# A second search over 64 candidates in place of 112 in the routing stage, and the first half's pick by differences

## The chip, the cores and the metric

The kernel runs on one core of a Trainium2 chip. The time is device microseconds of one execution. Before the change it is 5573.85 us (median of 3 runs, 5572.99 to 5580.89). The core has five engines that run their own queues of instructions and wait for each other through semaphores: TensorE (PE, with its weight loads as PEld), VectorE (DVE), ScalarE (ACT), GpSimd (POOL) and SyncE (SP), which issues DMAs.

## The reference, cut to what matters

An encoder block (a Mamba-2 branch, differential attention, and a mixture of 16384 single-neuron experts) is applied to 1280 tokens of width 1024. The change is in the choice of the experts. For each token and each of 8 heads, a query is scored against two sets of 128 keys. The 16 best of each set are kept, the 256 pair sums are searched again for the 16 best, and each of these names an expert by its two keys:

```python
s_top, i_top = lax.top_k(s, K)                      # K = 16, s: (tokens, 8 heads, 2 halves, 128 keys)
cand = (s_top[:, :, 0, :, None] + s_top[:, :, 1, None, :]).reshape(tb, PEER_HEADS, K * K)
cand_idx = (i_top[:, :, 0, :, None] * PEER_N_KEYS + i_top[:, :, 1, None, :]).reshape(tb, PEER_HEADS, K * K)
best, pos = lax.top_k(cand, K)
expert = jnp.take_along_axis(cand_idx, pos, axis=-1)
gate = jax.nn.softmax(best, axis=-1)
```

## The kernel before, in words

The program is a row of stages with a barrier of all engines between two of them (`end_stage`): projection, Mamba, attention, mixing, `route`, `spread_gates`, `experts`. The change lies in `route`, which runs over 10 blocks of 128 tokens (TB = 10); a token is a partition.

In a block TensorE forms the queries (L1760) and the scores of 16 rows (8 heads by 2 halves) of 128 keys (L1770, `r_psc`, in PSUM). VectorE finds the 16 best of each row with the helper `top16`: MAX8 gives the 8 largest of a row (L1832), FIND_INDEX8 their positions (L1837), MATCH_REPLACE8 a copy in which they are struck out (L1838), a second MAX8 the next 8 (L1843), a second FIND_INDEX8 their positions (L1847); each is one instruction per row. Since both halves are sorted, a pair (a, b) of ranks can only be among the 16 best sums if (a+1)(b+1) is at most 16. So the candidates (L1856, `r_cand`) are not all 256 pairs: 4 rows of 16 and 12 rows of 4, 112 a head. `top16` searches these 8 rows of 112. Then the found position is taken apart into a rank in each half, `r_posf0` and `r_posf1` (L1873 to L1885), and each rank is compared with 0 to 15 into a mask of 128 slots by 16 (L1888, `r_hit0` and `r_hit1`), the second half first.

GpSimd multiplies a mask by the 16 keys of its head (L1720), adds the 16 columns by four halvings (L1726 three times, L1730 for the last), and so has the key number of each slot (`r_pick`). It does the second half first and then the first. `marked[j]` releases GpSimd for half j, `folded[j]` orders its own steps, `pick_done[j]` reports the pick.

The gates: VectorE subtracts the largest sum (L1878), ScalarE takes the exponential (L1742), and in the next block, behind the first 16 MAX8, VectorE forms the sum, the reciprocal and the product (`finish`, L1801, L1803, L1808; L1806 as well in three blocks). TensorE transposes the two picks and the gates (`turn`, L1778), and ScalarE copies them out (L1744). After the last block one DMA stores the result and the next stage begins.

The order on each engine is the written order of the code. `step` and `settle` are VectorE's waits for its own earlier instruction; `beat` is a memset of one column behind such a wait.

Of the kernel before, what the change touches and what calls it, by code (L numbers as in the profile page):

```python
# [21 lines left out]
U32 = mybir.dt.uint32  # L22
ALU = mybir.AluOpType
# [3 lines left out]
P = 128  # L27
# [15 lines left out]
KEYS, TOPK, PHEADS = 128, 16, 8  # L43
# [1610 lines left out]
def route(nc, c, xn, w_q, keys, routed, xn2_feat, expert_tok, gate_tok):  # L1654

    SLOTS, WIDE, NARROW = PHEADS * TOPK, 4, 4
    assert (WIDE + 1) * (NARROW + 1) > TOPK
    SPLIT = WIDE * TOPK  # L1660
    CANDS = SPLIT + (TOPK - WIDE) * NARROW
    with ExitStack() as ctx:
        sb = lambda n, s, d=F32: ctx.enter_context(nc.sbuf_tensor(n, s, d))
        ps = lambda n, s: ctx.enter_context(nc.psum_tensor(n, s, F32))
# [6 lines left out]
        topi = sb("r_topi", [P, 16, TOPK], U32)  # L1671
        topf = sb("r_topf", [P, 16, TOPK])
# [1 line left out]
        ccut = sb("r_ccut", [P, PHEADS, CANDS])  # L1674
        best = sb("r_best", [P, PHEADS, TOPK])
        pos = sb("r_pos", [P, PHEADS, TOPK], U32)
        posi = [sb(f"r_posi{j}", [P, SLOTS], U32) for j in range(4)]
        posf = [sb(f"r_posf{j}", [P, SLOTS]) for j in range(3)]
        rank = sb("r_rank", [P, TOPK])
        hit = [sb(f"r_hit{j}", [P, SLOTS, TOPK]) for j in range(2)]  # L1680
        pick = [sb(f"r_pick{j}", [P, SLOTS]) for j in range(2)]
        gate = sb("r_gate", [P, PHEADS, TOPK])
# [2 lines left out]
        out = sb("r_out", [P, 3, T])  # L1685
# [6 lines left out]
        dve_q, dve_f, pos_done, gate_done = (sem(f"r_{n}") for n in ("dve_q", "dve_f", "pos_done", "gate_done"))  # L1692
        marked, folded, pick_done = ([sem(f"r_{n}{j}") for j in range(2)] for n in ("marked", "folded", "pick_done"))
        shift_done, exp_done, turned, kept, stored = (sem(f"r_{n}") for n in ("shift_done", "exp_done", "turned", "kept", "stored"))

        with nc.Block() as block:
# [12 lines left out]

            @block.gpsimd  # L1710
            def _(pool):
                pool.iota(rank[:], pattern=[[1, TOPK]], base=0, channel_multiplier=0,
                          allow_small_or_imprecise_dtypes=True).then_inc(rank_done, 1)
                pool.wait_ge(rank_done, 1)
                with pool.Fori(0, TB) as n:

                    for j, rows in ((1, slice(8, 16)), (0, slice(0, 8))):
                        pool.wait_ge(marked[j], n + 1)
                        h4 = hit[j].rearrange("p (h s) r -> p h s r", h=PHEADS)
                        nc.gpsimd.tensor_tensor(h4, h4, topf[:, rows, :].unsqueeze(2).broadcast_to([P, PHEADS, TOPK, TOPK]),  # L1720
                                                ALU.mult).then_inc(folded[j], 1)
                        for fold in range(4):
                            width = TOPK >> (fold + 1)
                            pool.wait_ge(folded[j], 4 * n + fold + 1)
                            if width > 1:
                                nc.gpsimd.tensor_tensor(hit[j][:, :, 0:width], hit[j][:, :, 0:width], hit[j][:, :, width:2 * width],  # L1726
                                                        ALU.add).then_inc(folded[j], 1)
                            else:
                                pool.wait_ge(turned, n)
                                nc.gpsimd.tensor_tensor(pick[j][:].unsqueeze(2), hit[j][:, :, 0:1], hit[j][:, :, 1:2],  # L1730
                                                        ALU.add).then_inc(pick_done[j], 1)
# [62 lines left out]
            def _(dve):  # L1794
# [16 lines left out]
                def block_of(n, more):  # L1811

                    links, beats = [0], [0]

                    def beat():
                        beats[0] += 1
                        return nc.vector.memset(pace[:, beats[0] - 1:beats[0]], 0.0)

                    def step(ins):
                        ins.then_inc(dve_q, 1)  # L1820
                        links[0] += 1

                    def settle():


                        dve.wait_ge(dve_q, n * PER + links[0])
                        beat()

                    def top16(rows, val, idx, src, cut_, after_max, after_first):

                        for j in range(rows):
                            ins = nc.vector.max(val[:, j, 0:8], src[:, j, :])  # L1832
                        step(ins)
                        after_max()
                        settle()
                        for j in range(rows):
                            nc.vector.max_index(idx[:, j, 0:8], val[:, j, 0:8], src[:, j, :])  # L1837
                            ins = nc.vector.match_replace(cut_[:, j, :], val[:, j, 0:8], src[:, j, :], -3e38)  # L1838
                        step(ins)
                        settle()  # L1840
                        after_first()
                        for j in range(rows):
                            ins = nc.vector.max(val[:, j, 8:16], cut_[:, j, :])  # L1843
                        step(ins)
                        settle()
                        for j in range(rows):
                            ins = nc.vector.max_index(idx[:, j, 8:16], val[:, j, 8:16], cut_[:, j, :])  # L1847
                        step(ins)

                    dve.wait_ge(sc_done, n + 1)  # L1850
                    if more:
                        dve.wait_ge(dve_q, n * PER)
                    beat()
                    top16(16, top, topi, psc, cut, lambda: finish(n - 1) if more else None, lambda: beat().then_inc(sc_read, 1))
                    for a0, an, at, bn in ((0, WIDE, 0, TOPK), (WIDE, TOPK - WIDE, SPLIT, NARROW)):
                        nc.vector.tensor_tensor(cand[:, :, at:at + an * bn].rearrange("p h (a b) -> p h a b", a=an),  # L1856
                                                top[:, 0:8, a0:a0 + an].unsqueeze(3).broadcast_to([P, PHEADS, an, bn]),
                                                top[:, 8:16, 0:bn].unsqueeze(2).broadcast_to([P, PHEADS, an, bn]), ALU.add)
                    dve.wait_ge(dve_q, n * PER + links[0])
                    for j in range(2):  # L1860
                        dve.wait_ge(pick_done[j], n)
                    if isinstance(n, int) and 1 <= n <= GB:
                        nc.vector.scalar_tensor_tensor(out=expert_tok[:, n - 1, :], in0=pick[1][:], scalar=float(KEYS), in1=pick[0][:],
                                                       op0=ALU.mult, op1=ALU.add)
                    step(nc.vector.tensor_copy(topf[:], topi[:]))
                    settle()
                    top16(PHEADS, best, pos, cand, ccut, lambda: None, lambda: None)
                    settle()

                    posr = pos.rearrange("p h s -> p (h s)")  # L1870
                    for j, (by, op) in enumerate(((4, ALU.logical_shift_right), (2, ALU.logical_shift_right),
                                                  (3, ALU.bitwise_and), (12, ALU.bitwise_and))):
                        ins = nc.vector.tensor_scalar(posi[j][:], posr, by, None, op)  # L1873
                    step(ins)
                    step(nc.vector.tensor_copy(posf[2][:], posr))

                    dve.wait_ge(turned, n)
                    nc.vector.tensor_tensor(gate[:], best[:], best[:, :, 0:1].broadcast_to([P, PHEADS, TOPK]),  # L1878
                                            ALU.subtract).then_inc(shift_done, 1)
                    settle()  # L1880
                    nc.vector.scalar_tensor_tensor(out=posf[0][:], in0=posi[1][:], scalar=-12.0, in1=posi[0][:], op0=ALU.add, op1=ALU.max)
                    step(nc.vector.scalar_tensor_tensor(out=posf[1][:], in0=posf[2][:], scalar=float(SPLIT), in1=posi[3][:],
                                                        op0=ALU.is_lt, op1=ALU.mult))
                    settle()
                    nc.vector.tensor_tensor(posf[1][:], posf[1][:], posi[2][:], ALU.add).then_inc(pos_done, 1)  # L1885
                    dve.wait_ge(pos_done, n + 1)
                    for j in (1, 0):
                        nc.vector.tensor_tensor(hit[j][:], rank[:].unsqueeze(1).broadcast_to([P, SLOTS, TOPK]),  # L1888
                                                posf[j][:].unsqueeze(2).broadcast_to([P, SLOTS, TOPK]), ALU.is_equal).then_inc(marked[j], 1)
                    assert links[0] == PER, links  # L1890

                block_of(0, False)
# [708 lines left out]
```

## Time and profile before

| what | value |
|---|---|
| median of 3 runs | 5573.85 us |
| profiled execution | 5575.44 us, span 5573.9 us |
| busy: PE, DVE, ACT, POOL | 4870.0, 3702.3, 1552.7, 2674.9 us |
| `route`, from the first weights' load to the store | about 2328.6 to 2749.7 us |
| `spread_gates` | to about 3060 us |
| `experts` | from there to the end |

A stretch of the span is read by the busy time of each engine in it; an engine that is busy for nearly all of a stretch makes its length, unless its instructions only look long because they wait for something inside. A row of the order of time gives the start, the duration, the engine, the line and the operation with its tiles; of several like instructions in a row only one row is shown, with their count, and its duration is that of all of them. VectorE's next instruction may start before the previous one's recorded end, so the cost of an instruction in a row is the distance between two starts.

### The profile page before, as it was taken

To read this page: it belongs to the slowest core of one execution; us is meant where nothing else is said; L and a number is where in the kernel's file an instruction comes from. 1 tells how busy PE (TensorE), PEld (TensorE's weight loads), DVE (VectorE), ACT (ScalarE), POOL (GpSimd) and SP (SyncE) were. 2 spreads that over 40 slices of the span, in tenths; PEclk is the share of its full clock that TensorE was granted. 3 is DMA by queue.
4 is the path that set the end of the run, shared out by engine and by line. 5 is a ranking of instruction groups with operands and counts; after the bars stand their busy time and mean duration, and the time that the engine had idled before them with its cause. 6 is when DMAs were issued, how large, how long until landed. Compare 5 with 4: busy or idle time off the path is not lost. (4 is left out here: it accounts for less than half of the span.)

```text
span 5573.9 us, 71302 instructions
## 1 busy us (share of the span) xinstructions
PE 4870.0 (87%) x24196; PEld 3922.8 (70%) x24196; DVE 3702.3 (66%) x7002; ACT 1552.7 (28%) x2712; POOL 2674.9 (48%) x1888
## 2 busy tenths in 40 slices
PE   7999995554899699854297799999999999999999
PEld 6888884443344386554286688888888888888888
DVE  2000003776588422299797788888888888888888
ACT  3111101553577421100196222222222221212221
POOL 4222210553255110045576566666666666666664
PEclk9999997777899899977698899999999999999999
DMA  3222212001311232300068876767767777677676
GB/s 127 85 85 84 81 52 65 23 28 50 112 64 57 108 137 80 114 0 0 24 197 231 295 242 234 252 237 244 244 234 247 249 243 245 234 248 240 234 250 215
DMA packets 350547, 862.58 MB, mean 155 GB/s; under 512 B 27048, under 2 KB 161992, under 8 KB 350152
## 3 DMA queue, kind: packets, MB, share of 16 engines
q1 hardware_dynamic: 228880, 413.49, 22.9%
q0 software_dynamic: 120992, 446.13, 22.9%
q10 hardware_dynamic: 576, 1.84, 0.1%
q8 instruction: 38, 0.62, 0.0%
q14 instruction: 61, 0.50, 0.0%
HBM read 733.33 MB, written 126.71 MB: 154 GB/s over the span
## 5 line engine op out<-in xcount | busy, mean ns | idle before, releaser
L2291 PE MATMUL e_ph<-e_x,e_u 128*128 128x512 f32 (+1 forms) x6144 | 1380.8, 363 | 52.1 <-DVE e_x L2356 52.1
L2291 PEld LDWEIGHTS e_ph<-e_x,e_u 128*128 128x128 f32 x6144 | 1127.6, 188 | 220.6 <-issue 42.5
L2313 PE MATMUL e_po<-e_v,e_w 128*128 128x512 f32 x4608 | 1185.1, 393 | 12.9 <-POOL e_v L2249 11.0
L2313 PEld LDWEIGHTS e_po<-e_v,e_w 128*128 128x128 f32 x4608 | 859.7, 188 | 163.4 <-POOL e_v L2249 11.3
L310 PE MATMUL proj_acc<-xn,w_tile 128*128 128x512 f32 x3600 | 705.8, 358 | 3.7 <-POOL xn L350 3.7
L310 PEld LDWEIGHTS proj_acc<-xn,w_tile 128*128 128x128 f32 x3600 | 598.9, 188 | 110.7 <-POOL xn L350 4.1
L2206 ACT ACTIVATE e_act<-e_ph 128x512 f32<-128x512 f32 (+1 forms) x256 | 139.6, 545 | 1817.7 <-PE e_ph L2291 1817.7
L2388 DVE TENSOR_TENSOR e_acc<-e_acc,e_po 128x512 f32<-128x512 f32 x768 | 516.5, 679 | 172.7 <-PE e_po L2313 172.7
L2405 DVE SCALAR_TENSOR_TENSOR e_tok<-e_row,e_slot,e_tok 128x1024 f32<-128x1024 f32 x384 | 586.4, 1540 | 2.5 <-DMA e_tok<-h_tok_dram 2.5
L2244 POOL TENSOR_TENSOR e_u<-e_u_raw,e_u 128x1024 fp32r<-128x1024 f32 x128 | 380.4, 2972 | 426.0 <-ACT e_u L2189 426.0
L2394 DVE SCALAR_TENSOR_TENSOR e_row<-e_row,e_tok 128x1024 f32<-128x1024 f32 x384 | 571.1, 1493 | 5.6 <-DMA e_row<-in_u_rows,expert_tok 5.6
L2258 POOL DMA_INDIRECT e_row<-in_v_exp,expert_tok x384 | 444.4, 1157 | 219.1 <-DVE e_tok L2405 138.4
L2258 POOL DMA_INDIRECT e_row<-in_u_rows,expert_tok x384 | 446.9, 1164 | 211.3 <-DVE e_row L2394 132.3
L288 DVE COPY proj_out<-proj_acc 128x1280 f32<-128x1280 f32 x25 | 37.3, 1492 | 672.2 <-PE proj_acc L310 672.2
L2377 DVE TENSOR_TENSOR e_w<-e_act,e_w 128x512 fp32r<-128x512 f32 (+1 forms) x256 | 432.6, 1690 | 5.0 <-ACT e_w L2213 5.0
L344 POOL TENSOR_TENSOR w_tile<-w_raw,w_tile 128x1024 fp32r<-128x1024 f32 x50 | 120.3, 2405 | 524.1 <-ACT w_tile L192 524.1
L2249 POOL TENSOR_TENSOR e_v<-e_v_raw,e_v 128x1024 fp32r<-128x1024 f32 x128 | 327.8, 2561 | 59.3 <-ACT e_v L2193 59.3
L1072 POOL TENSOR_SCALAR ex<-ex,sm 128x640 f32<-128x640 f32 (+1 forms) x80 | 196.0, 2450 | 184.7 <-DVE sm L1348 184.7
L2015 PE MATMUL g_acc<-g_second,g_first 128*128 128x128 f32 x1792 | 253.0, 289 | 27.4 <-DVE g_second L2001 26.4
L2015 PEld LDWEIGHTS g_acc<-g_second,g_first 128*128 128x128 f32 x1792 | 218.6, 193 | 62.0 <-DVE g_second L2001 42.7
L1560 PE MATMUL mx_acc<-mx_src,mx_w 128*128 128x512 f32 (+1 forms) x1152 | 232.8, 363 | 27.8 <-DVE mx_src L1605 24.2
L1560 PEld LDWEIGHTS mx_acc<-mx_src,mx_w 128*128 128x128 f32 x1152 | 194.5, 191 | 66.0 <-issue 16.9
(307 smaller groups left out, 6696.2 us busy)
## 6 DMA issues: line engine op xcount, KB each, us to landing
e_u_raw<-in_u_exp SPq DMA_DIRECT2D x128, 512.0 KB
e_v_raw<-in_v_exp SPq DMA_DIRECT2D x128, 512.0 KB, 3.4
gates_dram<-g_out SPq DMA_DIRECT2D x7, 8192.0 KB, 30.4
e_g<-gates_dram SPq DMA_DIRECT2D x128, 448.0 KB, 3.6
feat_dram<-proj_out POOLq DMA_DIRECT2D x50, 640.0 KB, 5.7
w_raw<-in_w_feat SPq DMA_DIRECT2D x50, 512.0 KB, 4.7
raw<-feat_dram SPq DMA_DIRECT2D x32, 640.0 KB, 5.2
mx_gate<-feat_dram SPq DMA_DIRECT2D x16, 640.0 KB, 4.1
```

The costliest lines, as they stand in the source:

```text
L310: last = nc.tensor.matmul(acc[b][:, s, 0:tn], w[b][p][:, k, :], xn[q][:, k, t0:t0 + tn], start=(k == 0 and i == 0), stop=(k == DC - 1 and ...
L1560: last = nc.tensor.matmul(acc[b][:, s, 0:tn], w[b][p][:, k, :], src[q][:, k, t0:t0 + tn], start=(k == 0 and i == 0), stop=(k == DC - 1 and ...
L2015: last = nc.tensor.matmul(acc[p][:, j, :], first[p][:, j, :], second[p][:, j, :], start=True, stop=True)
L2244: nc.gpsimd.tensor_tensor(whole(u[b][1]), u_raw[:], whole(u[b][0]).bitcast(F32), ALU.subtract).then_inc(u_lo, 1)
L2249: nc.gpsimd.tensor_tensor(lo[:], v_raw[:], hi[:].bitcast(F32), ALU.subtract).then_inc(v_lo, 1)
L2258: pool.indirect_dma_start(out=row[r % RB][:], out_offset=None, in_=u_rows if r < TOK_ROWS else v_rows, in_offset=bass.IndirectOffsetOnAxis ...
L2291: ins = nc.tensor.matmul(ph[q % 2][:, 0:tn], u[b][j][:, kk, :], xs[m][:, kk, t0:t0 + tn], start=(i == 0), stop=(i == 3 * DC - 1))
L2313: ins = nc.tensor.matmul(out, w[b][j][:, blk * P:(blk + 1) * P], v[2 * odd + b][m][:, half * HALF:(half + 1) * HALF], start=(n == 0 and (f ...
L2377: nc.vector.tensor_tensor(w[b][1][:, t0:t0 + tn], act_h[:, t0:t0 + tn], w[b][0][:, t0:t0 + tn].bitcast(F32), ALU.subtract).then_inc(w_lo, 1)
L2388: nc.vector.tensor_tensor(a, a, po[ring(t) % ORING][:], ALU.add).then_inc(o_added, 1)
L2394: nc.vector.scalar_tensor_tensor(out=row[m][:], in0=row[m][:], scalar=1.0, in1=tok[:, m % GB, :], op0=ALU.mult, op1=ALU.mult, accum_out=do ...
L2405: nc.vector.scalar_tensor_tensor(out=tok[:, m % GB, :], in0=row[m][:], scalar=slot[:, bass.ds(2 * RB * (p - TURN) + r, 1)], in1=tok[:, m % ...
```

## The change

The candidates are cut to 64 a head in four runs (`RUNS`): rank 0 of the first half with 16 ranks of the second, ranks 1 to 3 with 8, ranks 4 to 7 with 4, ranks 8 to 15 with 1. They start at positions 0, 16, 40 and 56.

The first half's key is found in another way. `r_begins` holds the position at which each of the 16 rows of candidates begins. A mask of 16 columns (L1886) marks every row that begins at or before the found position. In place of the first half's keys, `r_topf` now holds the first key and then the differences of neighbouring keys, so that the masked sum is the key itself. This comparison needs only the position as a float, and stands before the arithmetic for the second half. That takes the position modulo 8 or 4, by three products with a comparison each (L1889) and two maxima (L1893, L1895), and then the comparison with the rank (L1897). GpSimd takes the first half first and then the second.

```diff
--- before.py
+++ after.py
@@ -1655,10 +1655,10 @@
 
 
 
-    SLOTS, WIDE, NARROW = PHEADS * TOPK, 4, 4
-    assert (WIDE + 1) * (NARROW + 1) > TOPK
-    SPLIT = WIDE * TOPK
-    CANDS = SPLIT + (TOPK - WIDE) * NARROW
+    SLOTS = PHEADS * TOPK
+    RUNS = ((0, 1, 0, 16), (1, 3, 16, 8), (4, 4, 40, 4), (8, 8, 56, 1))
+    CANDS = 64
+    assert all((a0 + 1) * (bn + 1) > TOPK for a0, _, _, bn in RUNS) and TOPK == 16
     with ExitStack() as ctx:
         sb = lambda n, s, d=F32: ctx.enter_context(nc.sbuf_tensor(n, s, d))
         ps = lambda n, s: ctx.enter_context(nc.psum_tensor(n, s, F32))
@@ -1674,9 +1674,9 @@
         ccut = sb("r_ccut", [P, PHEADS, CANDS])
         best = sb("r_best", [P, PHEADS, TOPK])
         pos = sb("r_pos", [P, PHEADS, TOPK], U32)
-        posi = [sb(f"r_posi{j}", [P, SLOTS], U32) for j in range(4)]
-        posf = [sb(f"r_posf{j}", [P, SLOTS]) for j in range(3)]
-        rank = sb("r_rank", [P, TOPK])
+        posi = [sb(f"r_posi{j}", [P, SLOTS], U32) for j in range(2)]
+        posf = [sb(f"r_posf{j}", [P, SLOTS]) for j in range(4)]
+        rank, begins = sb("r_rank", [P, TOPK]), sb("r_begins", [P, TOPK])
         hit = [sb(f"r_hit{j}", [P, SLOTS, TOPK]) for j in range(2)]
         pick = [sb(f"r_pick{j}", [P, SLOTS]) for j in range(2)]
         gate = sb("r_gate", [P, PHEADS, TOPK])
@@ -1709,12 +1709,15 @@
 
             @block.gpsimd
             def _(pool):
+                for a0, an, at, bn in RUNS:
+                    pool.iota(begins[:, a0:a0 + an], pattern=[[bn, an]], base=at, channel_multiplier=0,
+                              allow_small_or_imprecise_dtypes=True)
                 pool.iota(rank[:], pattern=[[1, TOPK]], base=0, channel_multiplier=0,
                           allow_small_or_imprecise_dtypes=True).then_inc(rank_done, 1)
                 pool.wait_ge(rank_done, 1)
                 with pool.Fori(0, TB) as n:
 
-                    for j, rows in ((1, slice(8, 16)), (0, slice(0, 8))):
+                    for j, rows in ((0, slice(0, 8)), (1, slice(8, 16))):
                         pool.wait_ge(marked[j], n + 1)
                         h4 = hit[j].rearrange("p (h s) r -> p h s r", h=PHEADS)
                         nc.gpsimd.tensor_tensor(h4, h4, topf[:, rows, :].unsqueeze(2).broadcast_to([P, PHEADS, TOPK, TOPK]),
@@ -1852,7 +1855,7 @@
                         dve.wait_ge(dve_q, n * PER)
                     beat()
                     top16(16, top, topi, psc, cut, lambda: finish(n - 1) if more else None, lambda: beat().then_inc(sc_read, 1))
-                    for a0, an, at, bn in ((0, WIDE, 0, TOPK), (WIDE, TOPK - WIDE, SPLIT, NARROW)):
+                    for a0, an, at, bn in RUNS:
                         nc.vector.tensor_tensor(cand[:, :, at:at + an * bn].rearrange("p h (a b) -> p h a b", a=an),
                                                 top[:, 0:8, a0:a0 + an].unsqueeze(3).broadcast_to([P, PHEADS, an, bn]),
                                                 top[:, 8:16, 0:bn].unsqueeze(2).broadcast_to([P, PHEADS, an, bn]), ALU.add)
@@ -1862,31 +1865,37 @@
                     if isinstance(n, int) and 1 <= n <= GB:
                         nc.vector.scalar_tensor_tensor(out=expert_tok[:, n - 1, :], in0=pick[1][:], scalar=float(KEYS), in1=pick[0][:],
                                                        op0=ALU.mult, op1=ALU.add)
-                    step(nc.vector.tensor_copy(topf[:], topi[:]))
+                    nc.vector.tensor_copy(topf[:, 8:16, :], topi[:, 8:16, :])
+                    nc.vector.tensor_copy(topf[:, 0:8, 0:1], topi[:, 0:8, 0:1])
+                    step(nc.vector.scalar_tensor_tensor(out=topf[:, 0:8, 1:TOPK], in0=topi[:, 0:8, 1:TOPK], scalar=1.0,
+                                                        in1=topi[:, 0:8, 0:TOPK - 1], op0=ALU.mult, op1=ALU.subtract))
                     settle()
                     top16(PHEADS, best, pos, cand, ccut, lambda: None, lambda: None)
                     settle()
 
                     posr = pos.rearrange("p h s -> p (h s)")
-                    for j, (by, op) in enumerate(((4, ALU.logical_shift_right), (2, ALU.logical_shift_right),
-                                                  (3, ALU.bitwise_and), (12, ALU.bitwise_and))):
-                        ins = nc.vector.tensor_scalar(posi[j][:], posr, by, None, op)
-                    step(ins)
-                    step(nc.vector.tensor_copy(posf[2][:], posr))
+                    for j, by in enumerate((7, 3)):
+                        nc.vector.tensor_scalar(posi[j][:], posr, by, None, ALU.bitwise_and)
+                    step(nc.vector.tensor_copy(posf[0][:], posr))
+
 
                     dve.wait_ge(turned, n)
                     nc.vector.tensor_tensor(gate[:], best[:], best[:, :, 0:1].broadcast_to([P, PHEADS, TOPK]),
                                             ALU.subtract).then_inc(shift_done, 1)
                     settle()
-                    nc.vector.scalar_tensor_tensor(out=posf[0][:], in0=posi[1][:], scalar=-12.0, in1=posi[0][:], op0=ALU.add, op1=ALU.max)
-                    step(nc.vector.scalar_tensor_tensor(out=posf[1][:], in0=posf[2][:], scalar=float(SPLIT), in1=posi[3][:],
-                                                        op0=ALU.is_lt, op1=ALU.mult))
+                    nc.vector.tensor_tensor(hit[0][:], begins[:].unsqueeze(1).broadcast_to([P, SLOTS, TOPK]),
+                                            posf[0][:].unsqueeze(2).broadcast_to([P, SLOTS, TOPK]), ALU.is_le).then_inc(marked[0], 1)
+                    for j, (below, of) in enumerate(((16, posf[0]), (40, posi[0]), (56, posi[1]))):
+                        ins = nc.vector.scalar_tensor_tensor(out=posf[1 + j][:], in0=posf[0][:], scalar=float(below), in1=of[:],
+                                                             op0=ALU.is_lt, op1=ALU.mult)
+                    step(ins)
                     settle()
-                    nc.vector.tensor_tensor(posf[1][:], posf[1][:], posi[2][:], ALU.add).then_inc(pos_done, 1)
+                    step(nc.vector.tensor_tensor(posf[1][:], posf[1][:], posf[2][:], ALU.max))
+                    settle()
+                    nc.vector.tensor_tensor(posf[1][:], posf[1][:], posf[3][:], ALU.max).then_inc(pos_done, 1)
                     dve.wait_ge(pos_done, n + 1)
-                    for j in (1, 0):
-                        nc.vector.tensor_tensor(hit[j][:], rank[:].unsqueeze(1).broadcast_to([P, SLOTS, TOPK]),
-                                                posf[j][:].unsqueeze(2).broadcast_to([P, SLOTS, TOPK]), ALU.is_equal).then_inc(marked[j], 1)
+                    nc.vector.tensor_tensor(hit[1][:], rank[:].unsqueeze(1).broadcast_to([P, SLOTS, TOPK]),
+                                            posf[1][:].unsqueeze(2).broadcast_to([P, SLOTS, TOPK]), ALU.is_equal).then_inc(marked[1], 1)
                     assert links[0] == PER, links
 
                 block_of(0, False)
```

VectorE, from the candidate sums (`r_cand`) over the keys as floats (`r_topf`) to the second search, before:

```order
L1856 TENSOR_TENSOR r_cand<-r_top 128x8x64
L1856 TENSOR_TENSOR r_cand<-r_top 128x8x48
L1865 CAST r_topf<-r_topi 128x256
L1817 MEMSET r_pace 128x1
L1832 MAX r_best<-r_cand 128x8 x8
```

and now, with the lines of the new kernel:

```order
L1859 TENSOR_TENSOR r_cand<-r_top 128x8x16
L1859 TENSOR_TENSOR r_cand<-r_top 128x8x24
L1859 TENSOR_TENSOR r_cand<-r_top 128x8x16
L1859 TENSOR_TENSOR r_cand<-r_top 128x8x8
L1868 CAST r_topf<-r_topi 128x128
L1869 CAST r_topf<-r_topi 128x8
L1870 SCALAR_TENSOR_TENSOR r_topf<-r_topi 128x8x15
L1820 MEMSET r_pace 128x1
L1835 MAX r_best<-r_cand 128x8 x8
```

Two sums have become four, and one cast has become two casts and a difference (L1870).

VectorE, from the last search of a block to the next block's first, before (`r_posi` and `r_posf` are the positions taken apart, `r_hit` the masks, `r_gate` the gates, `r_pace` the memsets behind a wait):

```order
L1817 MEMSET r_pace 128x1
L1873 TENSOR_SCALAR r_posi<-r_pos 128x128 x4
L1875 CAST r_posf<-r_pos 128x128
L1878 TENSOR_TENSOR r_gate<-r_best 128x128
L1817 MEMSET r_pace 128x1
L1881 SCALAR_TENSOR_TENSOR r_posf<-r_posi 128x128
L1882 SCALAR_TENSOR_TENSOR r_posf<-r_posf,r_posi 128x128
L1817 MEMSET r_pace 128x1
L1885 TENSOR_TENSOR r_posf<-r_posf,r_posi 128x128
L1888 TENSOR_TENSOR r_hit<-r_rank,r_posf 128x2048 x2
L1817 MEMSET r_pace 128x1
L1832 MAX r_top<-r_psc 128x8 x16
```

and now:

```order
L1883 TENSOR_TENSOR r_gate<-r_best 128x128
L1820 MEMSET r_pace 128x1
L1886 TENSOR_TENSOR r_hit<-r_begins,r_posf 128x2048
L1889 SCALAR_TENSOR_TENSOR r_posf<-r_posf 128x128
L1889 SCALAR_TENSOR_TENSOR r_posf<-r_posf,r_posi 128x128 x2
L1820 MEMSET r_pace 128x1
L1893 TENSOR_TENSOR r_posf<-r_posf 128x128
L1820 MEMSET r_pace 128x1
L1895 TENSOR_TENSOR r_posf<-r_posf 128x128
L1897 TENSOR_TENSOR r_hit<-r_rank,r_posf 128x2048
L1820 MEMSET r_pace 128x1
L1835 MAX r_top<-r_psc 128x8 x16
```

The two comparisons into `r_hit` stood together at the end. Now the first stands behind the gate subtraction, and three products and two maxima follow it before the second.

## Rows read from the trace of the kernel before

**Rows 1.** Busy time by stretch (PE, PEld, DVE, ACT, POOL; PEclk, DMA share, GB/s).

```profile
2355.80:2729.30 373.50, 173.87 (x1467) 166.61 (x1467) 368.91 (x2214) 28.28 (x37) 183.55 (x91) 0.71 0.01 2
2729.30:2748.00 18.70, 0.04 (x1) 0.04 (x1) 4.45 (x4) 0.00 (x0) 17.98 (x10) 0.50 0.00 0
```

**Rows 2.** Waits of that stretch: who waited for whom, total us, times, longest.

```profile
DVE r_top L1832 <- PE r_psc L1770: 28.4, 1, 28.4
POOL r_hit L1720 <- DVE r_hit L1888: 211.3, 10, 61.1
```

**Rows 3.** Order of time, one block: start us, us, engine, line, operation.

```profile
2563.13 1.13 DVE L1856 TENSOR_TENSOR r_cand<-r_top 128x512 f32<-128x512 f32 x2
2564.18 0.28 DVE L1865 CAST r_topf<-r_topi 128x256 f32<-128x256 uint32 x1
2564.51 0.27 DVE L1832 MAX8 r_best<-r_cand 128x8 f32<-128x112 f32 x1
...
2574.28 0.22 DVE L1875 CAST r_posf<-r_pos 128x128 f32<-128x128 uint32 x1
2574.41 0.28 DVE L1878 TENSOR_TENSOR r_gate<-r_best 128x128 f32<-128x128 f32 x1
2574.62 0.28 DVE L1881 SCALAR_TENSOR_TENSOR r_posf<-r_posi 128x128 f32<-128x128 uint32 x1
...
2574.82 0.28 DVE L1882 SCALAR_TENSOR_TENSOR r_posf<-r_posf,r_posi 128x128 f32<-128x128 f32 x1
2575.15 0.29 DVE L1885 TENSOR_TENSOR r_posf<-r_posf,r_posi 128x128 f32<-128x128 f32 x1
...
2575.47 4.49 DVE L1888 TENSOR_TENSOR r_hit<-r_rank,r_posf 128x2048 f32<-128x2048 f32 x2
2577.84 6.51 POOL L1720 TENSOR_TENSOR r_hit<-r_hit,r_topf 128x2048 f32<-128x2048 f32 x1 [16.59 <-DVE r_hit L1888]
2579.89 0.30 DVE L1832 MAX8 r_top<-r_psc 128x8 f32<-128x128 f32 x1
...
2583.61 0.89 DVE L1808 TENSOR_TENSOR r_gate<-r_gate,r_gsum 128x128 f32<-128x128 f32 x1
```

**Rows 4.** Order of time, the last block and the tail.

```profile
2723.76 0.28 DVE L1878 TENSOR_TENSOR r_gate<-r_best 128x128 f32<-128x128 f32 x1
...
2727.20 6.47 POOL L1720 TENSOR_TENSOR r_hit<-r_hit,r_topf 128x2048 f32<-128x2048 f32 x1 [16.60 <-DVE r_hit L1888]
...
2729.79 4.03 DVE L1808 TENSOR_TENSOR r_gate<-r_gate,r_gsum 128x128 f32<-128x128 f32 x1
...
2738.52 4.49 POOL L1720 TENSOR_TENSOR r_hit<-r_hit,r_topf 128x2048 f32<-128x2048 f32 x1
...
2747.51 0.40 POOL L1730 TENSOR_TENSOR r_pick<-r_hit 128x128 f32<-128x128 f32 x1
```

**Rows 5.** Order of time, a place in the expert stage, VectorE and GpSimd.

```profile
4005.61 0.56 DVE L2370 TENSOR_TENSOR e_act<-e_act,e_g 128x384 f32<-128x384 f32 x1 [0.19 <-ACT e_act L2206]
4006.09 1.22 DVE L2394 SCALAR_TENSOR_TENSOR e_row<-e_row,e_tok 128x1024 f32<-128x1024 f32 x1
4006.60 2.96 POOL L2244 TENSOR_TENSOR e_u<-e_u_raw,e_u 128x1024 fp32r<-128x1024 f32 x1 [3.47 <-ACT e_u L2189]
...
4007.23 2.75 DVE L2377 TENSOR_TENSOR e_w<-e_act,e_w 128x384 fp32r<-128x384 f32 x1
```

**Rows 6.** VectorE groups by shape: xcount | busy us, mean ns | idle before.

```profile
L1847 DVE FIND_INDEX8 r_topi<-r_top,r_cut 128x8 uint32<-128x128 f32 x160 | 41.9, 284 | 0.0
...
L1843 DVE MAX8 r_top<-r_cut 128x8 f32<-128x128 f32 x160 | 31.9, 278 | 0.5
...
L1847 DVE FIND_INDEX8 r_pos<-r_best,r_ccut 128x8 uint32<-128x112 f32 x80 | 19.8, 269 | 0.0
...
L1843 DVE MAX8 r_best<-r_ccut 128x8 f32<-128x112 f32 x80 | 15.0, 260 | 0.4
```

**Rows 7.** Order of time, GpSimd at the stage's start.

```profile
2328.67 0.14 POOL L1712 IOTA r_rank<- 128x16 f32 x1 [31.92 <-POOLq L87]
```

## The prediction

> **What bounds the kernel now.** I read the time by stage first, then the waits inside the routing stage, then its instructions in order of time. The chain that ended last says little here: it only reaches back into the final expert stage, which TensorE fills. The change touches one stage, `route`, and the stages follow each other behind a barrier, so what matters is which engine makes this stage long. In the window from the first top-16 instruction to the last comparison VectorE is busy 368.91 of 373.50 us, TensorE 173.87 and GpSimd 183.55; after it come 18.70 us in which GpSimd alone works (17.98 busy) [rows 1]. In the waits of that window VectorE has one, 28.4 us, for the first scores, and that lies ahead of its first instruction; GpSimd waits 211.3 us in all for VectorE's comparisons [rows 2]. So the stage is ten blocks of VectorE work in a row, plus a tail in which GpSimd works off the last block's two comparisons. A microsecond more or less on VectorE in a block counts in full, ten times. TensorE and ScalarE are off this path.
>
> One block in order of time [rows 3]: two candidate sums start at 2563.13, the cast of the keys at 2564.18, the second search at 2564.51 and runs for some 9 us, the gate subtraction starts at 2574.41, the position arithmetic follows, the two comparisons (L1888, 4.49 us for the pair) start at 2575.47, and the next block's first MAX8 runs from 2579.89.
>
> The important thing in rows 3 and 4 is not a semaphore wait. GpSimd's multiply (L1720) takes 6.51 us where VectorE's second comparison runs at its start, and 4.49 us where it runs alone [rows 3, 4]: it starts at 2577.84, and 2579.96, the end of the pair, plus 4.49 is within 0.1 of its end. In the other direction VectorE's gate scaling (L1808, 128x128) takes 0.89 us in the block and 4.03 us in the tail, where it starts at 2729.79 and ends at 2733.82, 0.15 us after the multiply's end at 2733.67 [rows 3, 4]. MAX8 beside the same multiply is not held up. So a GpSimd tensor_tensor and a VectorE instruction that reads two SBUF tensors exclude each other, each for its whole length. And who gets in when both want it: in the expert stage GpSimd's L2244 comes at 4006.60 during one such VectorE instruction (4006.09 to 4007.31), and VectorE's next one, L2377, issued with no gap at 4007.23, takes 2.75 us against 0.56 for a two-tensor product of the same size just before, ending 0.42 us after GpSimd's end at 4009.56 [rows 5]. The waiting GpSimd instruction thus goes in at the seam between two back-to-back VectorE ones.
>
> The Trainium skill states this in "SBUF — State Buffer", section "Who interferes with whom": a VectorE instruction with two SBUF inputs contends with a GpSimd instruction that reads SBUF, and whichever issues first holds the shared pair for the whole instruction while the other blocks. By that rule the change sets six VectorE instructions against GpSimd's chain, and the sum below comes to +58 us; without it they would cost their own length, and the sum would be about -21. The trace agrees with the rule (4.03 us for a 128x128 product).
>
> **The change, part by part, for one block.**
> - Second search over 64 candidates in place of 112: 16 MAX8, 16 FIND_INDEX8 and 8 MATCH_REPLACE8. For 16 elements more (112 to 128) MAX8 goes from 260 to 278 ns and FIND_INDEX8 from 269 to 284 ns [rows 6], some 1.0 ns an element. 48 elements fewer are 45 to 54 ns an instruction; 40 of them, with the replacement taken like the others, 1.8 to 2.2 us. No row shows a search of 64, so the saving might be as little as nothing (a fixed length) and as much as 2.5. I take 2.0, from the slope.
> - Candidate sums: two instructions over 896 elements now take 1.05 us from the first's start to the cast's [rows 3]. Four over 512 elements, at about 1.0 ns an element and 0.1 us each, take 0.9. Saving 0.2 (0 to 0.3).
> - Keys: the cast is followed 0.33 us later by the search [rows 3]. Now a cast of 128 (0.13 until the next starts, as 2574.28 to 2574.41), a tiny one (0.1) and a two-tensor difference with its wait (0.33, as 2574.82 to 2575.15). Cost 0.2. GpSimd is idle at this point, so nothing blocks the difference.
> - Position words: two fewer one-source instructions at 0.13: saving 0.3.
> - Sum so far: -2.3 us.
> - Position arithmetic: one more masked product (0.21, from 2574.62 to 2574.82) and one more maximum with its wait (0.33): +0.54, if nothing blocks them.
> - The move: the first comparison is now issued right behind the gate subtraction and releases GpSimd at once. Behind it on VectorE stand three masked products, two maxima and the second comparison, all reading two SBUF tensors. Behind GpSimd's multiply stand its three folds and the pick of the first half, each waiting only for its predecessor. Now both queues run against each other.
>
> What that costs: I follow the path from the gate subtraction's start (0) to the end of the next block's L1808, since whatever the interleaving is, GpSimd's work pins that point. Before: 2574.41 to 2584.50, 10.09 us [rows 3]. After: first comparison starts at 0.21; GpSimd starts 2.37 later (as 2575.47 to 2577.84), at 2.58; multiply, folds and pick take 9.39 (2738.52 to 2747.91 [rows 4]); in between GpSimd waits for the second comparison, 2.25 (half of 4.49); its second multiply, 4.49, and L1808 ends 0.15 behind it. Sum 18.86. The small VectorE instructions let in at GpSimd's seams hold it up by 0.1 to 0.5; I take 0.3: 19.15, or +9.05 us. Inside that, VectorE's small instructions wait out the multiply, and the two maxima and the second comparison the three folds, in turn. The 0.54 above lies within it.
> - Whole stage: nine blocks hand over to a next one: 9 x (9.05 - 2.3) = +60.8. The last block: -2.3, and its tail goes from 24.15 us (2723.76 to 2747.91 [rows 4]) to 0.21 + 2.37 + 9.39 + 2.25 + 9.39 + 0.3 = 23.9, -0.2. Total +58 us.
> - Free: the four more iota at the start. The existing one takes 0.14 us at 2328.67 [rows 7], and VectorE waits 28.4 us for its first scores [rows 2]; without that cover they would cost four times 0.14, 0.6 us. The transposes, ScalarE's copies and TensorE's products keep their slack; GpSimd's picks come within 24 us of the gate, well inside a block of 37 to 44 us.
>
> The profiled execution took 5575.44 us (span 5573.9), 1.6 above the median of 5573.85. From it the sum gives 5633; on the median 5632, which I forecast.
>
> **The rivals.**
> - *VectorE keeps the access through its burst* (ends on the other side). Its six instructions stand 0.21 to 0.33 us apart, and if GpSimd cannot get in at such short seams, it starts after the second comparison. Then each of nine blocks changes by 0.54 - 2.3 = -1.8, the last by -2.3, with a tail of 0.21 + 5.6 of comparisons and arithmetic + 2 x 9.39 = 24.8 (+0.6): -18, 5556 us. For it: GpSimd did wait once for L1888 in each block. Against it: that instruction was already running, and rows 5 show the seam being used. It decides if the first product behind the first comparison and the ones after it take their 0.28 us.
> - *Only the multiply gets in.* The folds wait for a semaphore each time, 0.08 us, and might lose to the VectorE instruction each time. Then VectorE loses about 4.3 in the burst, the second comparison comes before the folds, and L1808 waits for two or three folds: its end comes at about 14.8 instead of 10.09, net 4.7 - 2.3 = +2.4, nine times, -1.8 for the last block: +20, 5594 us. Against it: after two maxima with waits of their own GpSimd has a fold ready at each seam.
> - *The search doesn't shrink.* If the 40 instructions are bound by something fixed, 20 us come back: 5652. Against it is the difference by size in rows 6.
> - *The exclusion costs nothing here* and GpSimd's earlier start shortens the tail: -21, 5553. Against it: the 4.03 us row. It counts with the first rival.
>
> **How the numbers follow.** Forecast 0.76, with its own range 5620 to 5645. Only the multiply 0.09; VectorE keeps the access, or no exclusion, 0.09 together; search doesn't shrink 0.04; stalls that happen in some blocks only and end near zero, 0.02. 0.2% of this kernel is 11 us, about what a measurement can tell from no change. Faster takes the 0.09, within 0.2% the 0.02, slower the other 0.89. The range for 8 in 10 starts at 5592, below the "only the multiply" case by little, and ends at 5648, where most of the missing search saving is in.
>
> **What the new profile would show.** MAX8 and FIND_INDEX8 of 64 wide near 0.21 us. The first masked product or the second at over 4 us, a maximum at over 2 us, the other at about 1.3, the second comparison longer than 2.28 by a fold. L1808's counterpart at 1.4 us or more. From one block's gate subtraction to the next, 44 us in place of 37.35 (373.50 / 10). If all five small instructions take 0.3 us, the forecast is wrong at the seam; if they are long but the stage is not, the cost lies where I say but something else gave back as much.

## The result and the profile after

The changed kernel takes 5629.43 us (median of 4 runs) against 5573.54 for the kernel before beside it (also 4 runs): slower, by a ratio of 1.0096 with a 95% interval of 1.0081 to 1.0112. The forecast was 5632.

By stretch, as in [rows 1], with columns for PE, PEld, DVE, ACT and POOL, then PEclk, the DMA share and GB/s:

```profile
2362.00:2797.30 435.30, 173.27 (x1467) 166.50 (x1467) 430.31 (x2263) 28.29 (x37) 192.69 (x95) 0.68 0.01 3
2797.30:2807.00 9.70, 0.00 (x0) 0.00 (x0) 4.89 (x4) 0.00 (x0) 9.39 (x6) 0.50 0.00 0
```

From the first MAX8 to the last comparison VectorE now needs 435.30 us in place of 373.50, and looks busy for 430.31 of them. Then 9.70 us in place of 18.70 go by while GpSimd works off the rest; VectorE's 4.89 us there are the last block's gates, held up by it. From the first MAX8 to the last pick the routing takes 445.0 us in place of 392.0, which is +52.9 unrounded. The two profiled spans differ by 58.2; the stage began 6 us later in this execution. Its beginning varies from 2351.8 to 2362.1 us over the kernels below, though the stages ahead of it are the same in all, so the length of the routing by itself is the sharper measure, and the table further on uses it. It comes from one profiled execution of each kernel, so how far it varies between executions is not measured.

One block in order of time, the rows that answer to [rows 3]:

```profile
2565.86 0.28 DVE L1883 TENSOR_TENSOR r_gate<-r_best 128x128 f32<-128x128 f32 x1
2566.07 2.29 DVE L1886 TENSOR_TENSOR r_hit<-r_begins,r_posf 128x2048 f32<-128x2048 f32 x1
...
2568.27 0.28 DVE L1889 SCALAR_TENSOR_TENSOR r_posf<-r_posf 128x128 f32<-128x128 f32 x1
2568.44 4.50 POOL L1723 TENSOR_TENSOR r_hit<-r_hit,r_topf 128x2048 f32<-128x2048 f32 x1 [22.77 <-DVE r_hit L1886]
2568.48 4.80 DVE L1889 SCALAR_TENSOR_TENSOR r_posf<-r_posf,r_posi 128x128 f32<-128x128 f32 x2
2573.01 4.47 POOL L1729 TENSOR_TENSOR r_hit<-r_hit 128x1024 f32<-128x1024 f32 x3
2573.32 2.28 DVE L1893 TENSOR_TENSOR r_posf<-r_posf 128x128 f32<-128x128 f32 x1
...
2575.65 1.29 DVE L1895 TENSOR_TENSOR r_posf<-r_posf 128x128 f32<-128x128 f32 x1
...
2576.97 2.65 DVE L1897 TENSOR_TENSOR r_hit<-r_rank,r_posf 128x2048 f32<-128x2048 f32 x1
2577.56 2.33 POOL L1733 TENSOR_TENSOR r_pick<-r_hit 128x128 f32<-128x128 f32 x1
2579.55 0.29 DVE L1835 MAX8 r_top<-r_psc 128x8 f32<-128x128 f32 x1
...
2579.84 4.49 POOL L1723 TENSOR_TENSOR r_hit<-r_hit,r_topf 128x2048 f32<-128x2048 f32 x1
...
2583.27 1.22 DVE L1811 TENSOR_TENSOR r_gate<-r_gate,r_gsum 128x128 f32<-128x128 f32 x1
```

Read it as two queues on one resource. GpSimd's multiply starts at 2568.44, 0.17 after VectorE's first product. It takes its undisturbed 4.50 us. VectorE's second product is issued 0.04 later. Alone, in a narrower window:

```profile
2568.48 4.60 DVE L1889 SCALAR_TENSOR_TENSOR r_posf<-r_posf,r_posi 128x128 f32<-128x128 f32 x1
```

It should take 0.28 us and ends at 2573.08, 0.14 after the multiply's end. The third product follows directly (it starts at 2573.00), and both go in before the first fold. A fold here is one of GpSimd's three halvings (L1729). Then they take turns: the first maximum (2.28) ends with the first of the three folds, the second maximum (1.29) with the second, the second comparison (2.65 in place of 2.29) waits for the third, and GpSimd's pick (2.33 in place of 0.40) waits for the comparison. None of this shows as idle time or as a wait: VectorE's busy time rises instead.

The last block, answering to [rows 4]:

```profile
2783.64 0.28 DVE L1883 TENSOR_TENSOR r_gate<-r_best 128x128 f32<-128x128 f32 x1
...
2797.87 4.39 DVE L1811 TENSOR_TENSOR r_gate<-r_gate,r_gsum 128x128 f32<-128x128 f32 x1
...
2806.61 0.40 POOL L1733 TENSOR_TENSOR r_pick<-r_hit 128x128 f32<-128x128 f32 x1
```

From the gate subtraction to the last pick's end it is 23.37 us in place of 24.15.

The second search, answering to [rows 6]:

```profile
L1850 DVE FIND_INDEX8 r_pos<-r_best,r_ccut 128x8 uint32<-128x64 f32 x80 | 15.8, 219 | 0.0
...
L1846 DVE MAX8 r_best<-r_ccut 128x8 f32<-128x64 f32 x80 | 11.1, 211 | 0.4
```

260 ns have become 211, and 269 have become 219.

### The profile page after: what moved, and what is told of

It is laid out like the page before. It is cut to its first block and busy times, and to the rows that moved or that the text cites. A ratio compares the mean times of both kernels' runs of the same rounds, so it can differ in the third digit from the quotient of the medians.

```text
span 5632.1 us, 71362 instructions
## 1 busy us (share of the span) xinstructions
PE 4868.1 (86%) x24196; PEld 3920.7 (70%) x24196; DVE 3764.0 (67%) x7052; ACT 1552.9 (28%) x2712; POOL 2654.5 (47%) x1892
```

## The experiments

The theory: a VectorE instruction that reads two tensors from SBUF and a GpSimd tensor_tensor exclude each other, and the moved comparison sets six of the former against GpSimd's chain. The first rival: what costs is in the new instructions themselves. The second: VectorE waits for GpSimd whatever it reads. Each ratio compares the median of 4 to 11 runs with runs of the kernel before beside them. "Routing" is the length from the first MAX8's start to the last pick's end in the profiled execution; the differences are taken before rounding.

| kernel | ratio to before, 95% interval | routing, us | against before |
|---|---|---|---|
| before | | 392.0 | |
| after | 1.0096 [1.0081, 1.0112] | 445.0 | +52.9 |
| `late` | 0.9968 [0.9958, 0.9977] | 374.1 | -17.9 |
| `wide` | 1.0003 [0.9994, 1.0012] | 394.0 | +2.0 |
| `move` | 1.0141 [1.0125, 1.0156] | 470.1 | +78.1 |
| `psum` | 0.9969 [0.9957, 0.9982] | 374.6 | -17.5 |
| `psum_gsum` | 0.9957 [0.9944, 0.9971] | 366.2 | -25.9 |
| `late_gsum` | 0.9957 [0.9944, 0.9971] | 368.9 | -23.1 |

### `late`: the new instructions without the move

```diff
     settle()
-    nc.vector.tensor_tensor(hit[0][:], begins..., posf[0]..., ALU.is_le).then_inc(marked[0], 1)
     for j, (below, of) in enumerate(((16, posf[0]), (40, posi[0]), (56, posi[1]))):
...
     dve.wait_ge(pos_done, n + 1)
+    nc.vector.tensor_tensor(hit[0][:], begins..., posf[0]..., ALU.is_le).then_inc(marked[0], 1)
     nc.vector.tensor_tensor(hit[1][:], rank..., posf[1]..., ALU.is_equal).then_inc(marked[1], 1)
```

> The changed kernel with one instruction moved: the first half's comparison stands directly ahead of the second half's, behind the products and maxima; GpSimd's order stays first half, then second. Theory (VectorE instructions with two SBUF inputs and GpSimd's tensor_tensor exclude each other, and the move sets them against each other): the five small instructions take 0.28 us each, GpSimd's first multiply 6.5 us, the gate scaling 0.9 us; per block 0.54 - 2.3 = -1.8 us against the kernel before, in all -18, about 5556 us, ratio 0.9968. Rival (the new instructions themselves, the is_le mask or the products, are what costs): the time stays near 5629.

Measured: 5556.75 us, ratio 0.9968, routing -17.9. One block in order of time:

```profile
2565.41 0.29 DVE L1883 TENSOR_TENSOR r_gate<-r_best 128x128 f32<-128x128 f32 x1
...
2565.83 0.49 DVE L1887 SCALAR_TENSOR_TENSOR r_posf<-r_posf,r_posi 128x128 f32<-128x128 f32 x2
...
2567.01 2.29 DVE L1895 TENSOR_TENSOR r_hit<-r_begins,r_posf 128x2048 f32<-128x2048 f32 x1
...
2569.22 2.29 DVE L1897 TENSOR_TENSOR r_hit<-r_rank,r_posf 128x2048 f32<-128x2048 f32 x1
2569.38 6.50 POOL L1723 TENSOR_TENSOR r_hit<-r_hit,r_topf 128x2048 f32<-128x2048 f32 x1 [14.79 <-DVE r_hit L1895]
...
2575.15 0.89 DVE L1811 TENSOR_TENSOR r_gate<-r_gate,r_gsum 128x128 f32<-128x128 f32 x1
```

The products take 0.49 for two, the comparisons 2.29 each, GpSimd's multiply 6.50 and the gate scaling 0.89. One instruction's place makes 71 us of routing. The first rival falls: ahead of GpSimd's release the same new instructions take only their own length.

### `wide`: the width of the search

```diff
-    CANDS = 64
+    CANDS, USED = 112, 64
...
+                nc.vector.memset(cand[:, :, USED:CANDS], -3e38).then_inc(padded, 1)
+                dve.wait_ge(padded, 1)
                 PER = 12
```

> The same as `late`, with the second search run over 112 columns again: 64 candidates and 48 columns set once to -3e38. Theory (the search's cost follows its width): 40 instructions a block by 50 ns, +2.0 us a block, +20 us over `late`, about 5576. Rival (a fixed cost per search instruction): as `late`, 5556.

Measured: 5576.85 us, routing 19.9 longer than `late`. The groups of the search:

```profile
L1853 DVE FIND_INDEX8 r_pos<-r_best,r_ccut 128x8 uint32<-128x112 f32 x80 | 19.8, 269 | 0.0
L1849 DVE MAX8 r_best<-r_ccut 128x8 f32<-128x112 f32 x80 | 15.1, 261 | 0.4
```

These are the durations of before (269 and 260 ns in [rows 6]). Forty instructions a block by some 49 ns are 1.96 us, ten times 19.6. The search is worth what its width says, between 112 and 64 columns; no run went below 64.

### `move`: the old instructions with the move

```diff
-    nc.vector.scalar_tensor_tensor(out=posf[0][:], in0=posi[1][:], scalar=-12.0, ...)
-    step(nc.vector.scalar_tensor_tensor(out=posf[1][:], in0=posf[2][:], ...))
+    step(nc.vector.scalar_tensor_tensor(out=posf[0][:], in0=posi[1][:], scalar=-12.0, ...))
+    settle()
+    nc.vector.tensor_tensor(hit[0][:], rank..., posf[0]..., ALU.is_equal).then_inc(marked[0], 1)
+    step(nc.vector.scalar_tensor_tensor(out=posf[1][:], in0=posf[2][:], ...))
     settle()
     nc.vector.tensor_tensor(posf[1][:], posf[1][:], posi[2][:], ALU.add).then_inc(pos_done, 1)
     dve.wait_ge(pos_done, n + 1)
-    for j in (1, 0):
-        nc.vector.tensor_tensor(hit[j][:], rank..., posf[j]..., ALU.is_equal).then_inc(marked[j], 1)
+    nc.vector.tensor_tensor(hit[1][:], rank..., posf[1]..., ALU.is_equal).then_inc(marked[1], 1)
```

GpSimd takes the first half first, as in the changed kernel.

> The kernel before with the move alone: 112 candidates, the old arithmetic, but the first half's comparison issued as soon as its rank is there, ahead of the last product and sum, and GpSimd taking the first half first. Theory (exclusion): the path from the gate subtraction to the end of the gate scaling goes from 10.09 us to about 19.0 (18.6 as in the changed kernel, and one more wait of 0.33), nine times +8.9, about +80 us, 5654, ratio 1.0143. Rival (the new instructions cost, not their place): within 5 us of the kernel before.

Measured: 5651.90 us, ratio 1.0141, routing +78.1. One block:

```profile
2567.95 0.29 DVE L1878 TENSOR_TENSOR r_gate<-r_best 128x128 f32<-128x128 f32 x1
...
2568.49 2.29 DVE L1883 TENSOR_TENSOR r_hit<-r_rank,r_posf 128x2048 f32<-128x2048 f32 x1
2570.70 0.29 DVE L1885 SCALAR_TENSOR_TENSOR r_posf<-r_posf,r_posi 128x128 f32<-128x128 f32 x1
2570.86 4.49 POOL L1720 TENSOR_TENSOR r_hit<-r_hit,r_topf 128x2048 f32<-128x2048 f32 x1 [25.41 <-DVE r_hit L1883]
...
2571.03 4.47 DVE L1888 TENSOR_TENSOR r_posf<-r_posf,r_posi 128x128 f32<-128x128 f32 x1
...
2575.43 6.26 POOL L1726 TENSOR_TENSOR r_hit<-r_hit 128x1024 f32<-128x1024 f32 x3
...
2575.54 4.36 DVE L1890 TENSOR_TENSOR r_hit<-r_rank,r_posf 128x2048 f32<-128x2048 f32 x1
...
2583.54 3.23 DVE L1808 TENSOR_TENSOR r_gate<-r_gate,r_gsum 128x128 f32<-128x128 f32 x1
```

Here only three VectorE instructions stand behind the first comparison. The first got in ahead of the multiply, the sum (L1888) waited for it (4.47), and the second comparison waited for the first fold and then held up the second, which took 3.18 us; the three together took 6.26 in place of 4.34:

```profile
2577.83 3.18 POOL L1726 TENSOR_TENSOR r_hit<-r_hit 128x512 f32<-128x512 f32 x1
```

The interleaving is another one than in the changed kernel, yet the path from the gate subtraction (2567.95) to the end of the scaling (2586.77) is 18.82 us, against 18.63 there. From the start of GpSimd's first multiply it is 15.91 here and 16.05 there. So GpSimd's chain, with what the long comparison adds to it, sets the path, as the prediction's working assumed, and the number of VectorE's small instructions in between hardly does.

### `psum`: the changed kernel's order, without two SBUF inputs

```diff
-        posf = [sb(f"r_posf{j}", [P, SLOTS]) for j in range(4)]
+        posf = [None, None] + [sb(f"r_posf{j}", [P, SLOTS]) for j in (2, 3)]
...
-        pt = ps("r_pt", [P, 3, P])
+        pt = ps("r_pt", [P, 4, P])
+        near = ps("r_near", [P, 4, P])
+        posf[0:2] = [near[:, 0, :], near[:, 1, :]]
...
-                    for j, (below, of) in enumerate(((16, posf[0]), (40, posi[0]), (56, posi[1]))):
+                    for j, (below, of) in enumerate(((16, posr), (40, posi[0]), (56, posi[1]))):
```

`r_pt` is one slot wider in the three kernels with more tiles in PSUM; ScalarE copies the same three slots of it as before.

> The changed kernel in its own order, with two of the float positions (the found position and the second half's rank) in PSUM, so that none of the comparisons, products and maxima behind the gate subtraction reads two tensors from SBUF. Nothing else is changed. Theory (the exclusion is over SBUF's second read access): VectorE's six instructions run at their own length beside GpSimd, 6.0 us from the gate subtraction to the next MAX8, and GpSimd's earlier start shortens the tail by 2.5: about -19 us against the kernel before, 5554, ratio 0.9965. Rival (VectorE is held up by any GpSimd tensor_tensor, or by order alone): stays near 5629.

Measured: 5556.61 us, ratio 0.9969, routing -17.5 (about -19 was expected). One block:

```profile
2566.38 0.28 DVE L1885 TENSOR_TENSOR r_gate<-r_best 128x128 f32<-128x128 f32 x1
2566.59 2.28 DVE L1888 TENSOR_TENSOR r_hit<-r_begins,r_near 128x2048 f32<-128x2048 f32 x1
...
2568.79 0.29 DVE L1891 SCALAR_TENSOR_TENSOR r_near<-r_near,r_pos 128x128 f32<-128x128 f32 x1
2568.95 4.54 POOL L1725 TENSOR_TENSOR r_hit<-r_hit,r_topf 128x2048 f32<-128x2048 f32 x1 [17.19 <-DVE r_hit L1888]
...
2568.99 0.48 DVE L1891 SCALAR_TENSOR_TENSOR r_posf<-r_near,r_posi 128x128 f32<-128x128 f32 x2
...
2569.51 0.29 DVE L1895 TENSOR_TENSOR r_near<-r_near,r_posf 128x128 f32<-128x128 f32 x1
...
2570.18 2.29 DVE L1899 TENSOR_TENSOR r_hit<-r_rank,r_near 128x2048 f32<-128x2048 f32 x1
...
2576.11 1.26 DVE L1813 TENSOR_TENSOR r_gate<-r_gate,r_gsum 128x128 f32<-128x128 f32 x1
```

GpSimd's multiply runs from 2568.95 for 4.54 us, and two products, two maxima and the comparison run through it at their own length. The order is that of the changed kernel; only where two tiles lie is different (and the first product reads the position from `r_pos`), and 70.4 us of routing are gone. The first product and both maxima now write to PSUM as well, but the other two products and the comparison still write to SBUF beside the multiply and are not held up, so it is the second read from SBUF that counts. The second rival falls with it: VectorE does not wait for GpSimd as such. The Trainium skill says so in "SBUF — State Buffer", section "Who interferes with whom": a VectorE instruction with at most one SBUF input, outside the modes that use both ports, does not contend with GpSimd. The trace agrees, with 0.28 to 0.29 us a product beside the multiply. What is left of it is in the last row: the gate scaling still reads both tensors from SBUF and takes 1.26 us against 0.89 in `late`, which the expectation had left out.

### `psum_gsum` and `late_gsum`: the gate scaling as well

```diff
-        gsum = sb("r_gsum", [P, PHEADS])
+        gsum = near[:, 2, 0:PHEADS]          # psum_gsum
+        gsum = ps("r_gsum", [P, 512])[:, 0:PHEADS]   # late_gsum
```

> `psum` with the gates' sums (r_gsum) in PSUM too, so that the gate scaling no longer reads two tensors from SBUF. In `psum` the scaling took 1.23 us in place of 0.28, since it stood against GpSimd's second fold. Theory (exclusion by the second SBUF read): it takes 0.28 us, nine times -0.95, about -8.5 us against `psum`, 5548 us, ratio to the kernel before 0.9954. Rival (it waits for GpSimd whatever it reads, or the time comes back in the next wait): as `psum`, 5556.6.

> `late` with the gates' sums in PSUM. The scaling took 0.89 us there. Theory: 0.28 us, nine times -0.61, -5.5 us against `late`, about 5551 us. Rival: as `late`, 5556.8.

Measured: 5554.03 and 5554.04 us, both with a ratio of 0.9957, while the kernel before gave 5576.44 beside them. Expected were 5548 and 5551 us; against the kernel before beside them both are 22.4 us faster. The routing is 8.4 us shorter than in `psum` and 5.2 shorter than in `late` (expected 8.5 and 5.5). The scaling in `psum_gsum`, in order of time:

```profile
2576.57 0.29 DVE L1813 TENSOR_TENSOR r_gate<-r_gate,r_near 128x128 f32<-128x128 f32 x1
```

and in `late_gsum` (ns min/median/max, first and last start us):

```profile
L1811 DVE TENSOR_TENSOR r_gate<-r_gate,r_gsum x10: 280/286/289, 2395.4 to 2708.0; 128x128 f32<-128x128 f32 x10
```

By the routing's length both did what was expected. By the time alone neither is told from its parent, since the intervals overlap, and the 5548 us of `psum_gsum` were missed by 6. Both beat the kernel before and the changed one; between the two the runs don't decide.

## Why the prediction was right

- **Bound.** The routing was read as VectorE's work and a GpSimd tail, counting in full. In all seven kernels the total moved with the routing's length, against the kernel before beside them within 4 us. Shown.
- **The seam.** The prediction let GpSimd in between VectorE's first two or three instructions, and VectorE at each of GpSimd's seams. In the changed kernel it gets in behind the first product, in `move` behind the first too. The rival in which VectorE keeps the access through its burst would have given 5556; that only the multiply gets in, 5594. The rows show all three folds taken in turn. Both fell.
- **The price of the move.** From the gate subtraction to the end of the scaling 19.15 us were forecast, against 10.09 before; measured 18.63 (2565.86 to 2584.49). Of the +9.05, 8.54 came. The 0.3 for small instructions at the seams was mostly not needed: only the first fold was held up (4.47 for the three in place of 4.34). And the second comparison held up the pick by 1.93 (2.33 less 0.40) where 2.25 was taken. Nine times 0.51 is 4.6 of the 5 us by which the sum was too high; the tail is the rest.
- **The savings.** -2.3 us a block forecast. The distance of two gate subtractions went from 37.47 to 43.70 (2390.36 to 2783.64 in nine blocks), +6.23; with +8.54 on the path the rest is -2.31. (The 37.35 of the prediction is a tenth of the window, not this distance.) The first block, which has no contention, shows it directly: from the first MAX8 to the gate subtraction 28.3 us in place of 30.6. The search's 2.0 a block, for which the prediction allowed anything from nothing to 2.5, is confirmed by `wide` with 19.9 us in ten blocks.
- **The tail.** 23.9 us forecast, 23.37 measured: the same 0.13 at the seams and 1.93 for the pick stand in place of 0.3 and 2.25.
- **Sum.** +58 forecast, +52.9 in the routing and +55.9 in the median times. Since 76.9 (9 x 8.54) of cost stand against 23 of savings and a tail shorter by 0.8, the sign hung on the move alone. `late` shows the other side of it: the savings without the move are 17.9, where 18 had been worked out for a burst without contention.
- **Missed in detail.** The scaling was said to take 1.4 us or more; it takes 1.22. The sum let the pick's full 0.40 follow the comparison, but the second multiply starts 0.22 us behind the comparison's recorded end (2579.62 to 2579.84), and the scaling ends with that multiply.

## What to carry to other kernels

When a VectorE instruction is moved forward so that GpSimd can start earlier, count what VectorE still has to issue behind it with two SBUF operands: each of these may wait out a whole GpSimd instruction, and it shows as busy time, not as a wait. A 128x128 product here took 4.60 us in place of 0.28. The remedy was either to release GpSimd last, or to keep one of VectorE's operands in PSUM; both took back the whole of it.

Where GpSimd's work pins the end of the path, as here, its price needed no exact model of the turns: the path is GpSimd's chain plus what VectorE's long instruction adds to it, and two different interleavings gave 18.63 and 18.82 us. Other mixes were not run.

## What the runs showed of the hardware that was not expected

- At a GpSimd seam two VectorE instructions got in, not one: behind the multiply (ended 2572.94) the second and the third product both ran before the first fold, which had started at 2573.01 by the record and was held up by 0.13 us. The prediction's working relies on this, since it sets the two maxima and the second comparison against the three folds, but gives no row for it. The third product, in a narrower window:

```profile
2573.00 0.28 DVE L1889 SCALAR_TENSOR_TENSOR r_posf<-r_posf,r_posi 128x128 f32<-128x128 f32 x1
```

- One operand in PSUM costs next to nothing: 0.29 us in place of 0.28 for a small product, and 2.28 against 2.29 for the comparison of 128x2048. The cast of the position, which in `psum` writes to PSUM, takes 0.29 us in place of 0.22.
- GpSimd in turn was hardly held up by VectorE's instructions with one SBUF input: its multiply beside five of them took 4.54 us, against 4.49 alone.
